# Two transformer blocks on one core: another order of VectorE's and ScalarE's work in the seven-product feed-forward units

## What was changed

The change writes the same VectorE and ScalarE instructions of the three feed-forward networks in another order. TensorE's, SyncE's and GpSimd's lists are as they were. There are three parts.

First pairs of FFN 1 (`not scaled`) and of FFN 2 (`f == 1`), where more token work stands ahead of the weight splits:

```diff
 # ScalarE, first_pairs
                     if not scaled:
-                        token_hi(f, 0)
+                        for j in range(3):
+                            token_hi(f, j)
                     act.wait_ge(silu_in, CPU * (FIRST * f + 1))
                     split_hi(0)
...
                     gate_silus(0)
+                    if not scaled:
+                        token_hi(f, 3)
                     act.wait_ge(up_ready, CPU * (FIRST * f + 1))
                     split_hi(1)
...
-                        for j in range(1, N_STEPS):
+                        for j in (4, 5, 6):
                             token_hi(f, j)
 # VectorE, first_pairs
                     if not scaled:
                         tokens()
-                        token_sums(0)
+                        token_sums(0, 1, 2, 3)
+                        for j in range(3):
+                            token_lo(f, j)
                         split_lo(0)
-                        token_sums(1, 2, 3)
+                        token_lo(f, 3)
                         ups(0)
                         split_lo(1)
-                        for j in range(N_STEPS):
+                        for j in (4, 5, 6):
                             token_lo(f, j)
...
-                        tokens(range(3))
+                        tokens()
+                        token_sums(0, 1)
                         gates(0)
                         split_lo(0)
-                        tokens(range(3, KD))
+                        token_sums(2, 3)
                         ups(0)
                         split_lo(1)
-                        token_sums(0, 1, 2, 3)
```

The combined units. The first of them gets a function of its own, and from the first on, `weight_hi` of steps 4 to 6 of unit n+1 stands in unit n:

```diff
 # ScalarE
+                def first_combined(n):
                     part_copy(f, n, 0)
...
                     weight_hi(f, n, 6)
+                    part_copy(f, n, 2)
                     weight_hi(f, n + 1, 0)
+                    weight_hi(f, n + 1, 1)
+                    gate_silu_of(f, n, 1)
+                    weight_hi(f, n + 1, 2)
+                    weight_hi(f, n + 1, 3)
+                    gate_silu_of(f, n, 0)
+                    for j in (4, 5, 6):
+                        weight_hi(f, n + 1, j)
+
+                def combined(n):
+                    part_copy(f, n, 0)
+                    weight_hi(f, n + 1, 0)
+                    weight_hi(f, n + 1, 1)
+                    part_copy(f, n, 1)
+                    weight_hi(f, n + 1, 2)
                     part_copy(f, n, 2)
+                    weight_hi(f, n + 1, 3)
+                    weight_hi(f, n + 1, 4)
                     gate_silu_of(f, n, 1)
-                    weight_hi(f, n + 1, 1)
-                    weight_hi(f, n + 1, 2)
+                    weight_hi(f, n + 1, 5)
+                    weight_hi(f, n + 1, 6)
                     gate_silu_of(f, n, 0)
-                    weight_hi(f, n + 1, 3)
 # VectorE
+                def first_combined(n):
+                    quarter_sum(f, n, 1, 1)
+                    weight_lo(f, n + 1, 0)
                     weight_difference(f, n + 1)
                     quarter_sum(f, n, 1, 0)
                     weight_first(f, n + 1)
                     weight_lo(f, n + 1, 1)
                     quarter_sum(f, n, 0, 0)
                     weight_second(f, n + 1)
+                    weight_lo(f, n + 1, 2)
                     quarter_sum(f, n, 0, 1)
-                    weight_lo(f, n + 1, 2)
                     hidden_product(f, n, 1)
                     weight_lo(f, n + 1, 3)
                     hidden_product(f, n, 0)
...
                     weight_lo(f, n + 1, 5)
                     weight_fourth(f, n + 1)
                     weight_lo(f, n + 1, 6)
+
+                def combined(n):
+                    weight_lo(f, n + 1, 0)
+                    weight_difference(f, n + 1)
+                    weight_first(f, n + 1)
+                    weight_lo(f, n + 1, 1)
+                    weight_second(f, n + 1)
+                    weight_lo(f, n + 1, 2)
+                    quarter_sum(f, n, 1, 1)
+                    weight_lo(f, n + 1, 3)
+                    quarter_sum(f, n, 1, 0)
+                    weight_lo(f, n + 1, 4)
+                    quarter_sum(f, n, 0, 0)
+                    weight_lo(f, n + 1, 5)
+                    weight_fourth(f, n + 1)
+                    hidden_product(f, n, 1)
+                    quarter_sum(f, n, 0, 1)
+                    weight_lo(f, n + 1, 6)
+                    hidden_product(f, n, 0)
```

The last unit, on ScalarE, no longer holds the last `weight_hi` calls:

```diff
                     part_copy(f, LAST, 0)
-                    weight_hi(f, LAST, 4)
-                    weight_hi(f, LAST, 5)
-                    part_copy(f, LAST, 1)
-                    weight_hi(f, LAST, 6)
                     for k in range(CPU):
                         hidden_upper(f, k)
+                    part_copy(f, LAST, 1)
                     part_copy(f, LAST, 2)
```

More of the change, by code:

```diff
@@ L1702, in first_pairs @@
                     weight_hi(f, FIRST, 3)
-                def combined(n):
-                    first = scaled and n == FIRST
+                def first_combined(n):
                     part_copy(f, n, 0)
-                    if first:
+                    if scaled:
                         token_hi(f, 4)
                     weight_hi(f, n, 4)
-                    if first:
+                    if scaled:
                         token_hi(f, 5)
@@ L1784, in ffn @@
                 first_pairs()
-                for n in range(FIRST, LAST):
+                first_combined(FIRST)
+                for n in range(FIRST + 1, LAST):
                     combined(n)
@@ L2523, in ups, with tokens @@
                         cnt.expect(hidden)
-                def tokens(chunks=range(KD)):
+                def tokens():
                     dve.wait_ge(norm_lo, cnt.now(norm_lo))
@@ L2534, in tokens @@
                     else:
-                        for m in chunks:
+                        for m in range(KD):
                             part, k = m // (KD // 2), m % (KD // 2)
@@ L2599, in first_pairs @@
                     weight_lo(f, n, 6)
-                def combined(n):
+                def first_combined(n):
+                    quarter_sum(f, n, 1, 1)
+                    weight_lo(f, n + 1, 0)
                     weight_difference(f, n + 1)
-                    weight_lo(f, n + 1, 0)
-                    quarter_sum(f, n, 1, 1)
                     quarter_sum(f, n, 1, 0)
```

## The program it belongs to

```python
def swiglu(h, w_in, w_out):
    gate, up = jnp.split(h @ w_in, 2, axis=-1)
    return (jax.nn.silu(gate) * up) @ w_out
# h: 512 x 1024, gate and up: 512 x 2816 each, w_out: 2816 x 1024
# first block:  lat = lat + mod * rms_norm(swiglu(modulate(rms_norm(lat)), w_in, w_out))
# second block: h = h + 0.5 * swiglu_2(rmsnorm(h), w1, w3, w2)      (twice, mixer between)
```

## Where the time went without the edit

| | before |
|---|---|
| median of 3 runs | 1577.03 us (1576.75 to 1579.36) |
| profiled execution, whole | 1576.75 us |
| its span, first to last instruction | 1574.9 us |
| TensorE busy | 1556.0 us (99%) |
| VectorE busy | 1087.3 us (69%) |
| ScalarE busy | 662.4 us (42%) |
| HBM traffic | 108 GB/s over the span |

### Profiler output for the unedited kernel

The page is one execution under the profiler, slowest core; times in us unless marked ns, Lnnn a source line. Parts: engine busy times, 40 slices in busy tenths (PEclk is TensorE's granted clock), DMA queues, the critical chain, the costliest instruction groups (busy, mean ns, idle before and its releaser), DMA issues.

```text
span 1574.9 us, 23402 instructions
## 1 busy us (share of the span) xinstructions
PE 1556.0 (99%) x9729; PEld 1401.6 (89%) x9729; DVE 1087.3 (69%) x1314; ACT 662.4 (42%) x892; POOL 117.9 (7%) x106
## 2 busy tenths in 40 slices
PE   9999999999999999999999999999999999999998
PEld 7888888889999988878999988888988899998887
DVE  5897755688888773499888864346457888888433
ACT  4554275434444452354454552221323354445221
POOL 0100000020000000000000002135006000000000
PEclk9999999999999999999999999999999999999999
DMA  9544511203333233313332242333212233222332
GB/s 386 194 172 160 214 54 35 94 33 107 107 107 107 89 96 104 113 54 102 104 97 101 79 130 91 100 148 107 81 55 80 81 107 104 100 94 96 101 103 71
DMA packets 37580, 171.60 MB, mean 109 GB/s; under 512 B 3200, under 2 KB 5504, under 8 KB 30976
## 3 DMA queue, kind: packets, MB, share of 16 engines
q1 hardware_dynamic: 33152, 153.80, 28.6%
q0 software_dynamic: 4352, 16.78, 3.0%
HBM read 168.47 MB, written 2.10 MB: 108 GB/s over the span
## 4 chain that ended last, share of the span: by engine, by line
PE 79%; DVE 13%; DMA 4%; issue 2%; ACT 2%; POOL 0%; DVEq 0%; POOLq 0%; ACTq 0%
PE bank L581 78%; DVE slot L2420 4%; DMA w_pair<-in_ffn_in 3%; ACT slot L1633 1%; DVE xc_lo L2453 1%; DVE w_pair L2440 1%; DVE w_pair L2447 1%; DVE w_pair L2433 1%; DVE h L2480 1%; DVE xc L2537 1%; DVE xc L2460 1%; DMA w_raw<-in_ffn_out 1%; DVE w_all L1887 0%; DVE xT L2328 0%; DVE tmp L2518 0%
## 5 line engine op out<-in xcount | busy, mean ns | idle before, releaser
L581 PE MATMUL bank<-xc_hi,slot 128*128 128x256 f32 x3024 | 545.7, 283 | 3.3 <-DVE cbuf L2473 2.1
L581 PEld LDWEIGHTS bank<-xc_hi,slot 128*128 128x128 f32 x3024 | 472.2, 192 | 4.2 <-DVE slot L2420 2.5
L581 PE MATMUL bank<-xc_lo,slot 128*128 128x256 f32 x1512 | 427.9, 283 | 0.0
L1887 DVE TENSOR_TENSOR w_all<-w_raw,w_all 128x2048 fp32r<-128x2048 f32 (+2 forms) x86 | 168.7, 1962 | 216.7 <-ACT w_all L1340 216.2
L581 PE MATMUL bank<-g_rest,w_all 128*128 128x512 f32 (+1 forms) x988 | 303.0, 385 | 0.0
L581 PEld LDWEIGHTS bank<-xc_lo,slot 128*128 128x128 f32 x1512 | 290.3, 192 | 0.1
L1340 ACT ACTIVATE w_all<-w_raw 128x2048 fp32r<-128x2048 f32 (+2 forms) x88 | 142.8, 1623 | 305.2 <-PE bank L581 300.0
L2420 DVE TENSOR_TENSOR slot<-w_pair,slot 128x1024 fp32r<-128x1024 f32 x162 | 197.4, 1220 | 42.2 <-ACT slot L1633 42.1
L1633 ACT ACTIVATE slot<-w_pair 128x1024 fp32r<-128x1024 f32 x162 | 168.9, 1054 | 131.1 <-DVE w_pair L2440 85.3
L581 PEld LDWEIGHTS bank<-g_rest,w_all 128*128 128x128 f32 x988 | 184.3, 188 | 37.1
L581 PE MATMUL bank<-g_lo,w_all 128*128 128x512 f32 (+1 forms) x544 | 209.5, 385 | 0.0
(11 more groups left out here) (325 smaller groups left out, 2065.3 us busy)
## 6 DMA issues: line engine op xcount, KB each, us to landing
w_pair<-in_ffn_in SPq DMA_DIRECT2D x54, 1024.0 KB, 5.2
w_raw<-in_ffn_out SPq DMA_DIRECT2D x24, 768.0 KB, 4.2
mod_raw<-in_mod POOLq DMA_DIRECT2D x16, 1024.0 KB, 5.6
w_raw<-in_ffn_out SPq DMA_DIRECT2D x24, 640.0 KB, 3.9
w_raw<-in_ffn_in SPq DMA_DIRECT2D x12, 1024.0 KB, 4.9
w_raw<-in_gla_in SPq DMA_DIRECT2D x10, 1024.0 KB, 5.2
w_raw<-in_mix_in SPq DMA_DIRECT2D x10, 1024.0 KB, 4.9
mod_w<-in_mod SPq DMA_DIRECT2D x8, 1024.0 KB, 18.6
```

The lines of the kernel that those rows point to most:

```text
L581: return pe.matmul(out, lhs, rhs, start=first, stop=last, skip_group_check=True)
L1887: V.tensor_tensor(flat(w_lo[s])[:, 0:n], flat(w_raw[s])[:, 0:n], flat(w_hi[s])[:, 0:n].bitcast(F32), ALU.subtract).then_inc(lo_done[s], 1)
```

## Forecast, written ahead of the run

The prediction took TensorE, busy 99% of the span, as the bound. Its terms: 6.9 + 5.8 + (7.8 + 7.8 + 7.4) + 5 x 2.5 - 2.1 - 4.3 = 41.8 us, on 1576.75 giving 1618.5 us; range 1614 to 1623, wider 1609 to 1627.

## Measured

Run time went up by 2.8%.

The changed kernel takes 1621.74 us (median of 4 runs, 1619.08 to 1622.85) against 1576.89 us for the kernel before (4 runs, 1576.70 to 1579.36): a ratio of 1.0279, 95% interval 1.0261 to 1.0297. The change costs 45 us. The profiled execution took 1621.65 us with a span of 1619.8.

A forecast was written before the change was run, and what follows sets the result against it.

The forecast's parts named there:

- Gate 1 of FFN 1: First pairs of FFN 1: TensorE waits for `split_lo(0)` behind the token sums, a new stall of 6.9 us.
- Gate 1 of FFN 2: First pairs of FFN 2: five `tokens` instructions and two token sums ahead of `split_lo(0)` move gate 1 by 5.8 us.
- The step between the units: First into second combined unit: step 2 waits for the copy behind `weight_hi` of step 6; 7.8, 7.8 and 7.4 us.
- the second wait, at step 4: Behind the three later stalls: TensorE waits for `part_copy(n, 1)`, 1.8 us late at full clock, hidden by half clock.
- The clock: After each of five stalls TensorE runs at half clock for 5.0 us, costing 2.5 us each, 12.5 us.
- The later units: Later combined units: a loop of 20.2 us against TensorE's 20.16, taken as 0 us since the clock loss leaves slack.
- its own sign of being wrong: The prediction is wrong if the copy isn't waited for, the clock stays at 1.00, or small waits come every unit.
- the loop: Rival, chance 0.13: the loop of 20.2 us bounds the later units; 0.4 us more costs 8 us, 1626.5 us in all.
- Old waits and ends: FFN 2's waits at its first combined unit go, -2.1 us; the three memset waits at the ends go, -4.3 us.
- the held clock: Rival, chance 0.12: full clock holds through the stalls; 12.5 us go, a 1.8 us wait appears three times, 1611.5 us.
- The copy that isn't held: Rival, chance 0.06: VectorE runs further ahead, so only the first pairs lose; 1587 us.
- Faster: Rival, chance 0.04: VectorE's moved work lies beside TensorE and the waits go, 7.6 us, giving 1569 us.

The follow-up runs named there:

- experiment 2: The kernel before with only the new order of the first pairs of FFN 2; 1582.23 us, ratio 1.0023.
- experiment 4: The changed kernel with ScalarE's copy of bank 0 for the second combined unit ahead of the rounding of weights of steps 5 and 6; 1626.51 us, ratio 1.0302.
- experiment 5: The changed kernel with the first pairs of the kernel before and the new order of combined units starting four units later; 1603.30 us, ratio 1.0156.
- experiment 6: The changed kernel with the copy at step 4 ahead of the rounding of step 1's weights, from the second combined unit on; 1621.74 us, ratio 1.0277.
- experiment 8: The changed kernel with step 5's lower part and fourth sum before the third quarter sum, a hidden product after step 6's lower part, step 5's rounding before silu; 1617.05 us.

## Looking back

### Why the prediction came out as it did

1618.5 us was forecast, a rise of 41.8 us; it was 45. The places and the main mechanism were right, two terms not, and they made up for each other in part. That the time lies inside the narrow range of 1614 to 1623 us is owed to this in part, and that was luck.

- **Gate 1 of FFN 1**: 6.9 forecast, 7.1 measured. Gate 1 of FFN 2: 5.8 forecast, 5.8 by the delays (19.8 to 25.6). A stretch at half clock at 701 lies in this and cost nothing, as experiment 2 shows.
- **The step between the units**: 7.8, 7.8 and 7.4 forecast; 7.8, 7.5 (7.0 and the 0.5 us wait of before that went with it) and 7.2 measured. The sizes were right. The reason given, the copy's place behind `weight_hi` of step 6, is only the first wait of a row: experiment 4 removed most of it, and the sum of the two waits stayed in FFN 1 and grew a little in FFN 2. The prediction did name the second wait, at step 4, though as something that half clock hides (and its 0.7, 5.2 and 1.6 us make 7.5, not 7.6). What it missed is that the stall would come at any such step, whatever the unit (experiment 5).
- **The clock**: 5 x 2.5 = 12.5 us forecast, 2.3 + 2.3 + 1.6 + 1.9 + 1.6 = 9.7 measured. The start of the run was taken as the pattern, with TensorE working 5.0 us at half clock; only the counts speak for half clock there, 23 products against 47, as the row itself has a granted clock of 1.00. In this trace TensorE worked 4.75 and 5.01 us at half clock in two places and 3.39, 4.31 and 3.53 in the others, and about half of that is the loss. The term isn't fixed, though. By the same delays the same five stalls cost 10.0 us in experiment 6's trace and 12.5 in experiment 8's, where the longest stretch of work at half clock was 6.2 us:

```profile
354.49:364.73 10.24, 6.20 (x15) 4.88 (x16) 9.90 (x9) 8.12 (x8) 0.00 (x0) 0.50 0.05 7
```

The Trainium skill ("TensorE: Matmul & The Clock Gate", Part 1) speaks of a loss that is half of the throttled time. With TensorE's work in the five windows taken as that time, this gives an estimate of 10.5 us here, which the delays bear out to within 1 us.
- **The later units**: 0 forecast, 1.6 + 2.3 + 3.1 = 7.0 us measured. This step failed. The loop was taken as 15.0 + 5.2 = 20.2 us; it is 20.6 on average, 15.1 to 15.5 of list and 5.4 from the end of step 6's lower part to the next start of `weight_first`. The list's rows also hold 1.1 us in which VectorE waits for ScalarE's rounding (the kernel before has such a wait too). The prediction had this as a rival, 0.4 us too long and +8 us, and its own sign of being wrong, small waits in every unit, came in part: seven stand in the view, and the delay grew in nearly every later unit. The slack that the clock loss leaves, the reason for choosing 0, was used up within two units. Experiment 8 took 0.35 us out of the loop and the loss was gone.
- **Old waits and ends**: -2.1 forecast and -2.2 measured, -4.3 forecast and 1.3 + 1.7 + 1.9 = 4.9 us less measured.

Together: 7.1 + 5.8 + 22.5 + 9.7 + 7.0 - 2.2 - 4.9 = 45.0 us, against 44.9 between the two spans. Of the rivals, the held clock is ruled out by the windows. The copy that isn't held is ruled out by the three waits, and the loop came in beside the forecast, not in place of it. Faster is out by the time: the waits at the ends went as it said, but `split_lo(0)` and the copy came far later than their room.

### What to carry to other kernels

When a list is reordered so that work waits for a transfer earlier against the bounding engine's steps, that engine pays the difference once as a stall; to find it, compare where the landing falls within the unit in either order (17.0 and 10.1 us here), and don't stop at the first instruction that is held, as the next in line is late as well. A loop of load, list and release has to be shorter than the unit by more than the hand-overs that were not counted: here a loop 0.4 us longer than the unit made 7 us over 21 units. Before a large reorder, try the small move that its gain rests on by itself.

### What the runs showed of the hardware

The granted clock fell 2.1 to 5.1 us after TensorE had stopped (idle from 1320.37, half clock from 1322.42; idle from 351.39, half clock from 356.45), so its fall is not at one distance from the last product. In experiment 4 a wait of 2.16 us was followed by half clock in FFN 1 (from 410.52) and one of the same length in FFN 2 (restart at 786.72) was not; the waits of 1.7 us in the kernel before were not either. There were also stretches at half clock with TensorE busy throughout (3.41 of 3.41 us from 701.20, behind one-column and short products with no wait over 0.3 us), in places that changed from one profiled execution to the next: near 14, 179 (behind a wait of 1.25 us) and 680 to 704 us. Each costs 1 to 2 us where nothing hides it. They go with the differences between runs of one kernel: the kernel before took 1575.3 to 1577.3 us with a mean granted clock of 0.997, and 1580.1 to 1582.6 with 0.993. And products of float32 operands, 128 columns each, took some 0.22 us apiece in a row at full clock: the trace holds two records for each, 0.112 us apart, and I had counted one.
